# The last stage of a two-layer decoder trunk: sums, normalisation and bias spread over VectorE, ScalarE and GpSimd

**Profiler page.** How to read it: one execution, slowest core, us unless ns; L and a number is a source line. 1 busy time by engine, 2 the same in 40 slices (tenths; PEclk the granted TensorE clock), 3 DMA queues, 4 the chain that set the end, 5 groups by cost and what they waited for, 6 DMA issues and landing times.

```text
span 2712.6 us, 41388 instructions; the slowest of 8 cores (2664.1 to 2712.6 us)
## 1 busy us (share of the span) xinstructions
PE 1775.9 (65%) x15873; PEld 1219.1 (45%) x15873; DVE 1111.9 (41%) x1691; ACT 807.0 (30%) x1283; POOL 446.1 (16%) x542
## 2 busy tenths in 40 slices
PE   4999987995633565674338987689835566555420
PEld 3777763553432554553213433345524455444310
DVE  2666656665411121221255635544452122112169
ACT  1455555651211222222113336521212122222110
POOL 1000000002321233342000000000033233333000
PEclk8999998997767787888659995589968787788665
DMA  8899887767999999999675659479599899999656
GB/s 126 116 141 148 113 110 140 170 167 134 204 187 201 226 212 202 198 222 223 158 225 184 195 120 173 80 148 221 150 184 232 188 228 189 208 220 184 211 219 261
DMA packets 98529, 489.33 MB, mean 180 GB/s; under 512 B 40393, under 2 KB 40393, under 8 KB 48818
## 3 DMA queue, kind: packets, MB, share of 16 engines
q0 software_dynamic: 75664, 311.45, 65.8%
q1 hardware_dynamic: 22674, 175.24, 18.3%
HBM read 892.23 MB, written 195.80 MB: 401 GB/s over the span
## 4 chain that ended last, share of the span: by engine, by line
PE 48%; DMA 27%; DVE 9%; issue 6%; another core or an unknown queue 6%; ACT 4%; POOL 1%; DVEq 0%; ACTq 0%; SPq 0%; POOLq 0%
DMA wex<-w 20%; PE ps L639 10%; PE ps L1185 8%; PE ps L1400 6%; PE ps L388 5%; PE ps L392 5%; PE ps L1194 3%; PE ps L361 3%; PE ps L605 2%; DMA cq_yb<-ysc 2%; DMA wex<-wbf 2%; PE ps L594 1%; DMA wtap<-wtap 1%; DVE lnst L695 1%
## 5 line engine op out<-in xcount | busy, mean ns | idle before, releaser
L1185 PE MATMUL ps<-xT,wex 128*128 128x128 bf16 x6208 | 430.3, 239 | 437.4 <-DMA wex<-w 340.7
L1185 PEld LDWEIGHTS ps<-xT,wex 128*128 128x128 bf16 x6208 | 420.1, 109 | 469.2 <-issue 455.6
L1239 DVE TENSOR_TENSOR hid<-ps,sa 128x256 bf16<-128x256 f32 x97 | 41.2, 425 | 845.5 <-ACT sa L1214 820.8
L1214 ACT ACTIVATE sa<-ps 128x256 f32<-128x256 f32 x97 | 37.3, 384 | 825.9 <-PE ps L1185 825.9
L1276 POOL DMA_INDIRECT ysc<-y,g_idst x97 | 99.0, 1020 | 794.8 <-DVE y L1247 746.0
L1194 PE MATMUL ps<-wex,hid 128*128 128x512 bf16 x776 | 185.9, 383 | 49.9 <-DVE hid L1239 49.9
L448 DVE SCALAR_TENSOR_TENSOR yb<-ps,cf_sb,sg 32x300 bf16<-32x300 f32 x256 | 134.7, 526 | 142.0 <-ACT sg L426 139.2
L1247 DVE TENSOR_SCALAR y<-ps,g_gate 128x512 f32<-128x512 f32 x194 | 145.3, 751 | 85.6 <-PE ps L1194 75.0
L388 PE MATMUL ps<-hT,wsl 128*128 128x300 bf16 x1024 | 148.1, 300 | 18.8 <-DVE hT L306 12.1
L1222 ACT ACTIVATE y<-ps,g_gate 128x512 f32<-128x512 f32 x194 | 133.0, 687 | 65.9 <-PE ps L1194 64.3
L267 POOL DMA_DIRECT2D wbf<-w x48 | 25.1, 523 | 745.7 <-ACT hbq L1449 267.5
(11 more groups left out here) (231 smaller groups left out, 2519.2 us busy)
## 6 DMA issues: line engine op xcount, KB each, us to landing
wex<-w POOLq DMA_DIRECT2D x144, 1024.0 KB, 37.6
wbf<-w POOLq DMA_DIRECT2D x48, 1024.0 KB, 15.6
wex<-wbf SPq DMA_DIRECT2D x16, 3072.0 KB, 21.1
wsl<-win POOLq DMA_DIRECT2D x16, 1024.0 KB, 14.0
hres<-rt SPq DMA_DIRECT2D x16, 1024.0 KB, 12.2
cq_h<-hres SPq DMA_DIRECT2D x9, 1024.0 KB, 9.4
cq_ya<-ysc SPq DMA_DIRECT2D x9, 1024.0 KB, 6.4
cq_yb<-ysc SPq DMA_DIRECT2D x9, 1024.0 KB, 9.4
```

The costliest lines, as they stand in the source:

```text
L1185: m = pe.matmul(PH[:, c:c + 128], lhsT=w13[:, kc, c:c + 128], rhs=xT[l][i % 2][:, kc, :], start=(kc == 0), stop=(kc == NJ - 1))
```

**Starting point.**

| | before |
|---|---|
| time, median of 3 runs | 2718.54 us |
| lowest, highest | 2717.82, 2781.34 us |
| profiled execution, its time | 2713.65 us |
| its span on the slowest core (core 0) | 2712.6 us |
| spans of the 8 cores | 2664.1 to 2712.6 us |
| busy in 2610 to 2660 us: VectorE, ScalarE, GpSimd | 47.91, 2.09, 0.00 of 50 us |
| DMA in 2610 to 2660 us | share 0.83, 316 GB/s |
| issue to landing in the last stage, median: `fya`, `fyb`, `fh`, store of `fh` | 7.5, 10.6, 5.0, 6.3 us |

**Computes.**

```python
def layer_norm(x, g, b):
    mu = jnp.mean(xf, axis=-1, keepdims=True)
    var = jnp.mean(jnp.square(xf - mu), axis=-1, keepdims=True)
    y = (xf - mu) * lax.rsqrt(var + LN_EPS) * g + b
...
    ffn = hier_moe(h, ...)          # sum of the two chosen experts' outputs
    h = layer_norm(ALPHA * h + ffn, ln_ffn_g[layer], ln_ffn_b[layer])
return h[:, N_META:]
```

**Change tried.** GpSimd adds the two outputs of a tile in place (`fya` = `fya` + `fyb`), one tile ahead. VectorE computes ALPHA x `fh` + `fya`, the statistics and the centring with the gain; it totals tile i+1 between the centring of tile i and the reciprocal of tile i. ScalarE takes the root and multiplies the rows with the reciprocal. GpSimd adds the table of the bias, and SyncE stores the tile after that.

```diff
@@ -166,7 +166,7 @@
     p_ex, a_ex, v_ex = count("pe_experts"), count("act_experts"), count("dve_experts")
     p_q, a_q, v_q = count("pe_query"), count("act_query"), count("dve_query")
     p_at, a_at, v_at = count("pe_attend"), count("act_attend"), count("dve_attend")
-    a_fn, v_fn = count("act_final"), count("dve_final")
+    a_fn, v_fn, g_fn = count("act_final"), count("dve_final"), count("pool_final")
 
     d_tap = count("d_tap")
     d_cf, d_cb, d_bias, d_bdr = count("d_cf"), count("d_cb"), count("d_bias"), count("d_bdr")
@@ -1868,6 +1868,7 @@
             if i < NF:
                 if i >= 3:
                     sp.wait_ge(v_fn.h, v_fn.at('sum', i - 3))
+                    sp.wait_ge(g_fn.h, g_fn.at('y', i - 3))
                 for k in range(2):
                     sp.dma_start(out=fy[i % 3][k][:, :], in_=ysc[1][k * ROWS[1] + i * 128:k * ROWS[1] + (i + 1) * 128, :]).then_inc(d_fy[i % 3].h, d_fy[i % 3].up('y', i, by=16))
 
@@ -1877,7 +1878,7 @@
         for i in range(NF):
             sp_load_h(i + 2)
             load_y(i + 2)
-            sp.wait_ge(v_fn.h, v_fn.at('ln', i))
+            sp.wait_ge(g_fn.h, g_fn.at('ln', i))
             sp.dma_start(out=out_d[i * 128:(i + 1) * 128, :], in_=fh[i % 3][:, :]).then_inc(d_fo[i % 3].h, d_fo[i % 3].up('o', i, by=16))
         for k in range(3):
             sp.wait_ge(d_fo[k].h, d_fo[k].n)
@@ -1885,23 +1886,55 @@
     def dve_final():
         v, s = dve, v_fn
         v.wait_ge(v_ex.h, v_ex.n)
+
+        def total(i):
+            if i < NF:
+                r = fh[i % 3]
+                v.wait_ge(d_fh[i % 3].h, d_fh[i % 3].at('h', i))
+                v.wait_ge(g_fn.h, g_fn.at('y', i))
+                v.scalar_tensor_tensor(out=r[:, :], in0=r[:, :], scalar=ALPHA, in1=fy[i % 3][0][:, :], op0=ALU.mult, op1=ALU.add).then_inc(s.h, s.up('sum', i))
+
+        total(0)
         for i in range(NF):
             r = fh[i % 3]
-            v.wait_ge(d_fh[i % 3].h, d_fh[i % 3].at('h', i))
-            v.wait_ge(d_fy[i % 3].h, d_fy[i % 3].at('y', i))
-            v.scalar_tensor_tensor(out=r[:, :], in0=r[:, :], scalar=ALPHA, in1=fy[i % 3][0][:, :], op0=ALU.mult, op1=ALU.add).then_inc(s.h, s.up())
+            st, mv, sd, rs = lnw[i % 3]
             v.wait_ge(s.h, s.n)
-            v.tensor_tensor(out=r[:, :], in0=r[:, :], in1=fy[i % 3][1][:, :], op=ALU.add).then_inc(s.h, s.up('sum', i))
+            for q in range(4):
+                v.bn_stats(out=st[:, q, :], in_=r[:, q * 512:(q + 1) * 512]).then_inc(s.h, s.up())
+            v.wait_ge(s.h, s.n)
+            v.bn_aggr(out=mv[:, :], in_=st[:].rearrange("p a b -> p (a b)")).then_inc(s.h, s.up('var', i))
+            v.wait_ge(s.h, s.n)
             if i == 0:
                 v.wait_ge(d_gam.h, d_gam.at('ffn1'))
-                v.wait_ge(d_bet.h, d_bet.at('ffn1'))
-            dve_norm_rows(v, s, r, 128, i, gf, bf, a_fn, a_fn.at('sd', i), (i,))
+            v.scalar_tensor_tensor(out=r[:, :], in0=r[:, :], scalar=mv[:, 0:1], in1=gf[:, :], op0=ALU.subtract, op1=ALU.mult).then_inc(s.h, s.up('centre', i))
+            total(i + 1)
+            v.wait_ge(a_fn.h, a_fn.at('sd', i))
+            v.reciprocal(out=rs[:, :], in_=sd[:, :]).then_inc(s.h, s.up('rs', i))
 
     def act_final():
         for i in range(NF):
             st, mv, sd, rs = lnw[i % 3]
+            r = fh[i % 3]
             act.wait_ge(v_fn.h, v_fn.at('var', i))
             act.activation(out=sd[:, :], in_=mv[:, 1:2], func=AF.Sqrt, bias=EPS, scale=1.0).then_inc(a_fn.h, a_fn.up('sd', i))
+            act.wait_ge(v_fn.h, v_fn.at('rs', i))
+            act.activation(out=r[:, :], in_=r[:, :], func=AF.Copy, scale=rs[:, 0:1]).then_inc(a_fn.h, a_fn.up('scaled', i))
+
+    def pool_final():
+        def outputs(i):
+            if i < NF:
+                y = fy[i % 3]
+                pool.wait_ge(d_fy[i % 3].h, d_fy[i % 3].at('y', i))
+                pool.tensor_tensor(out=y[0][:, :], in0=y[0][:, :], in1=y[1][:, :], op=ALU.add).then_inc(g_fn.h, g_fn.up('y', i))
+
+        outputs(0)
+        for i in range(NF):
+            r = fh[i % 3]
+            outputs(i + 1)
+            pool.wait_ge(a_fn.h, a_fn.at('scaled', i))
+            if i == 0:
+                pool.wait_ge(d_bet.h, d_bet.at('ffn1'))
+            pool.tensor_tensor(out=r[:, :], in0=r[:, :], in1=bf[:, :], op=ALU.add).then_inc(g_fn.h, g_fn.up('ln', i))
 
 
 
@@ -1953,6 +1986,7 @@
         pool_mix(1)
         pool_route(1)
         pool_experts(1)
+        pool_final()
 
     def sp_program():
         sp_load()
```

**Effect.** The edit cost 0.91% of the run time.

| | before | after |
|---|---|---|
| time, median of 8 runs | 2714.39 us | 2741.88 us |
| ratio to before, 95% interval | | 1.0091 [1.0072, 1.011] |
| slowest span of the profiled execution | 2712.6 us (core 0) | 2733.8 us (core 5) |
| mean span of the 8 cores | 2695.7 us | 2720.1 us |
| last stage, first pass to end of last, by core | 100.3 to 105.1 us | 125.6 us on every core |

The ratio stands for 0.0091 x 2714 = 25 us. It lies in the last stage: its length from the first addition to the end of the last pass, read from each core's timeline, rose by 25.3 us on the cores that had 100.3, and the mean span by 24.4 us.

A forecast was written before the change was run, and what follows sets the result against it. VectorE was taken to bound the last stage, 100.3 us before; after the change 18.7 us to the first bias, six loops of 97.2 us and 13.8 us at the end gave 129.7 us, 29 us more: 2747 us, range 2727 to 2760.

The forecast's parts named there:

- a loop forms: Last stage: VectorE's total, reciprocal, ScalarE's scaling, GpSimd's bias and outputs wait on one another, 13.8 us a loop before any exclusion.
- An addition on GpSimd: GpSimd's two-input addition over 2048 columns: two to three fills of 1.82 us, 3.6 to 5.5 us, put at 4.56 us.
- do not overlap: GpSimd's additions and VectorE's passes with two tensor inputs do not run side by side; the 2.35 us centring joins the loop.
- The loop is 16.2 us: Last stage, per tile: the 13.8 us loop with VectorE's 2.35 us centring pass added.
- Reciprocal and handoffs: Term of the loop for VectorE's reciprocal and the handoffs between engines: about 0.5 us.
- the scaling: Term of the loop for ScalarE multiplying a tile's rows with the reciprocal: 1.90 us.
- Six loops: Middle of the last stage, six passes through the loop: 97.2 us.
- the start: Filling the pipeline of the last stage up to the first bias: about 18.7 us.
- the end: Bias, centring, scaling and bias that close the last stage: 13.8 us.
- If the two engines' passes overlap: Rival, chance 0.3: GpSimd's and VectorE's passes run side by side; last stage about 111 us, time 2729 us.
- Transfers hold a tile at about 11 us: Last stage, if additions were cheap and overlapped: the loop is some 9.5 us and transfers set the tile's time, about 11 us.
- The case that the kernel ends not slower: A GpSimd addition costs at most VectorE's 2.29 us and overlaps: loop some 9.5 us, kernel 2708 us.

**Why the prediction was right, and where its sizes were off.**

The change let GpSimd add a tile's two expert outputs and its bias table, and ScalarE scale its rows, so that VectorE has three long passes in place of five. The last stage went from 100.3 to 125.6 us, the kernel to 1.0091 [1.0072, 1.011] of its time. 2747 us was forecast, 2741.88 measured, against a forecast that used 2718.54 us for the kernel before; the ratio stands for 25 us and 29 were forecast.

**The main cause** has two parts. 16.7 of the 25.3 us are VectorE's centring pass (subtract the mean, multiply by the gain table) and GpSimd's additions taking turns, since each reads two tensors in SBUF: with the gain table in PSUM, so that the centring has one input in SBUF, and the outputs loaded ahead of the residual, the centring fell from 5.53 us to 2.35 and the stage to 108.9 us. The other 8.6 us are the path through GpSimd, the next tile's total, the reciprocal and ScalarE, 13.67 us a tile with nothing in its way, where VectorE alone had needed 12.53: with the reciprocal sent ahead of the total as well, a tile took 11.65 us in its most frequent pair of steps, and the kernel's time was that of the one before, 1.0007 [0.9985, 1.0029]. The two shares hold for this order of removal; with only the reciprocal moved the stage was 7 us shorter than that of the changed kernel, with late transfers in it.

- *VectorE bounds the stage, and the two passes taken from it do not shorten it, since a loop forms: total, reciprocal, scaling, bias, outputs of the tile after, total.* Right. The chain of waits runs along it, and ScalarE waited 12.55 us a tile for a reciprocal, though it had delivered the root for it 12.3 us earlier.
- *An addition on GpSimd, of which no row existed, costs two to three times GpSimd's 1.82 us fill of as many columns, 4.56 us.* Right: 4.49 us when nothing held it. The Trainium skill, "GPSIMD Engine Reference", section "Elementwise — side-by-side cycle accounting", has 4497 ns for this addition of 2048 float32 columns; the trace agrees.
- *Additions on GpSimd and VectorE's passes with two tensor inputs do not overlap, which puts the centring into the loop.* Right, and it was an assumption until the runs. The centring took 5.82 us when it started 0.8 us into a bias addition, and 2.35 us beside the same addition with the table in PSUM. The Trainium skill, "SBUF — State Buffer", section "Who interferes with whom", says that a VectorE instruction with two SBUF inputs contends with a GpSimd instruction that reads SBUF, one with at most one such input and outside the two-port modes does not; this case agrees on both halves, the second by the centring with its table in PSUM and by the four `bn_stats` of a tile, which took 2.47 us together beside a bias addition, as in the kernel before, where GpSimd computes nothing.
- *The loop is 16.2 us.* It is 15.70 us. The term that was too large is that of the passes in turn: bias, centring and outputs were put at 2 x 4.56 + 2.35 = 11.47 us and took 10.99, as a pass that had waited for the other engine ended 2.15 us (centring) or 4.35 us (addition) after it. Reciprocal and handoffs were some 0.4 us, not 0.5; the scaling was 2.00 us, not 1.90. Six loops took 94.2 us, not 97.2; the start 18.0, not 18.7; the end 13.4, not 13.8. That is the difference between 29 and 25 us.
- *If the two engines' passes overlap, the stage is 111 us.* With the centring's table in PSUM it was 108.9 to 110.2 us, but only with the outputs loaded first. With the gain in PSUM alone it was 110.3 to 115.1 us: the prediction had no term for the transfers of a loop that short. The outputs' loads stand behind a residual load that waits for the store of the tile three places back, and GpSimd needs these outputs one tile ahead.
- *Transfers hold a tile at about 11 us.* Not shown cleanly. With gain table in PSUM, outputs loaded first and reciprocal first a tile averaged 11.65 us in the most frequent pair of steps, and steps with late outputs or residual were longer; with the bias back on VectorE the outputs landed so late that the most frequent step was 14.68 us. The case that the kernel ends not slower did not arise, as an addition cost 4.49 us; its loop comes to 9.3 us by the prediction's own terms, not 9.5.
- What stays open: with the bias back on VectorE the stage was 12 us longer than before, the mean span of the cores 8.6 us, and the time of the slowest core only 1.0009 [0.9991, 1.0027]. With only the reciprocal moved the time was 1.0143 [1.0039, 1.0247] where the stage explains 1.006; the mean span of the cores agrees with the stage, 16.6 us, in two of its three executions, and the third lies 35 us above. A core's start of its last stage differed by some 60 us between the cores of one run, and by as much for one core between runs, so the stage lengths are the sharper measure.

**What to carry to other kernels.**

Before handing VectorE's passes to GpSimd, add up the time in which either engine reads two tensors in SBUF: here 2 x 4.49 + 2.29 + 2.35 = 13.6 us a tile, or 2 x 4.35 + 2 x 2.15 = 13.0 us if each has waited for its turn. Both are more than the 12.53 us that VectorE needed a tile before, so by this sum, which no run tested free of late transfers, no order of the work would win with these operands. A table that a pass reads for every tile can go to PSUM, which took the centring out of that sum (5.53 to 2.35 us). And when a chain crosses engines, send what the other engine waits for (the reciprocal, 0.15 us) before work that itself waits for a third (the total).

**What the runs showed of the hardware.**

- An instruction that is shut out shows as busy, not idle: 50.0 us of "busy" for eight additions of outputs that need 4.49 us each. Here a mean above that of the same operation and shape elsewhere was the sign.
- In the changed kernel, when both engines had a pass ready as the other ended, the one that had been waiting came first: the centring went ahead of GpSimd's next addition, though that stood directly behind the first in GpSimd's queue (start 2657.58 us, end 4.35 us after the centring's). In the other direction, with gain table in PSUM, outputs loaded first and reciprocal first, a total that became ready 0.14 us after a bias addition had begun (2663.86 against 2663.72 us) waited it out, 6.50 us.
- ScalarE's scaling of a tile in SBUF took 2.00 us in every kernel that had it, while VectorE or GpSimd worked beside it too.
- The slower loop was also the more even one: 15.70 us a tile and 125.6 us on all eight cores, as waits of up to 1.5 us for late outputs fell into the centring's turn, where the kernel before had 100.3 to 105.1 us, the longer ones with late transfers.
